# Moving a gate, a memset, a precision split and score products within a fused DeltaNet and forgetting-attention block

## The chip, the cores and the metric

The kernel runs on one core of a Trainium2 chip (trn2). The metric is the device time of one execution in microseconds (us), lower is better. Three runs of the kernel before took 967.72 to 968.24 us, with a median of 967.98 us. TensorE (called PE in the profile), VectorE (DVE), ScalarE (ACT), GpSimd (POOL) and SyncE (SP, which here only issues DMAs) each execute their own program in order. They meet only at semaphores: an instruction says what it waits for, and a later instruction of the same engine cannot pass it.

## The reference

One layer over 1024 tokens of width 1024 with two branches of 8 heads of width 64:

```python
h = rmsnorm(x, norm_w)
proj = h @ w_in            # DeltaNet q,k,v,z,b,a; FoX q,k,v,z,f; two merge gates
y_a = gated_deltanet(...)  # conv, silu, chunks of 64: triangular solve, then a scan over 16 chunks:
    u = w_c - kc_c @ state
    o = qg_c @ state + a_c @ u
    state = state * gl_c + kt_c.T @ u
  y_a = rmsnorm(o, norm_w) * silu(z)
y_b = forgetting_attention(...)  # softmax(q k^T / 8 + c_t - c_s) v, causal
  y_b = rmsnorm(o, on_w) * silu(z)
merged = sigmoid(g_a) * (y_a @ w_up_gdn) + sigmoid(g_b) * (y_b @ w_up_fox)
out = rmsnorm(x + merged @ w_out, final_norm_w)
```

All inputs and outputs are float32.

## The kernel before

Activations are kept transposed, features on partitions and tokens in columns. Every projection has 3 matmuls for each slice of 128 inputs: weights and activations are split into a high and a low part (`w_hi`, `w_lo`, `h_hi`, `h_lo`), and high*high, high*low and low*high are summed in PSUM, 512 columns at a time. ACT makes a high part by a copy, DVE the low part by a subtraction.

The order of the work is written out by hand. On PE, `fill(count)` puts `count` slices (3 matmuls each) of an independent product between the dependent matmuls of a branch, so that PE has work while DVE and ACT prepare the next dependent step. The filled product is itself in order: a new half tile first waits until its PSUM bank has been read (`pj_free`, `up_free`).

The recurrence (first block of the program, `for t in range(NT)`) goes through 8 tiles of 128 tokens, two chunks of 64 each. In every chunk PE does `from_state` (state times keys and queries, waits for `s_done`), `through` (waits for `r_step`, made by DVE) and `from_values`. DVE does `chunk(t, c)`: L908 decays the state, L913 and L917 make the right-hand side that `through` waits for, L919 copies the result, L923 adds it to the state. Beside it runs the z gate of the DeltaNet branch, one of four parts per tile: `z_exp` and `z_sigmoid` on ACT (L675, L679, L681), `z_plus` and `z_gate` on DVE (L929, L933). Part 0 first waits for `z_loaded`: SP brings all four parts of z from DRAM by 8 loads (L435), issued after the stores and loads of the triangular inverse (`tt_scratch`), because the z buffer `zg` holds that matrix until then. The state's start value is set by a memset in L879, ahead of DVE's loop of weight splits, whose last `split_lo` (L132) stands directly ahead of `chunk(0, 0)`.

The attention (second block) goes through 4 pairs of heads p, each in 13 steps: s = 0, and then v = 0 to 11. `max_scores(p, i)` (L2185) makes the scores of 12 pieces i, which `row_max` on DVE (L1897, L1899) turns into the maximum of each query; `turn_max` (L2202) and `spread_max` (L1911) bring the maxima back as a term that `key_scores` (L2216, L2220) adds. ACT's `weights` (L1630) exponentiates, `values` (L2248) multiplies with v. The score products use two pairs of PSUM banks in turn: `unit_free(u)` lets unit u start only when unit u - 2 has been read, by `row_max` or by `weights`. For v < 4, step v has the max pieces 4 + 2v and 5 + 2v. `turn_max(p, 0)` waits for `row_max(p, 3)`, `turn_max(p, 1)` for `row_max(p, 11)`. `out_gate` (L1936) and `add_squares` (L1930) on DVE belong to the output of the pair before; `high_part` (L1582) and `low_part` (L1849) split q and k.

Ahead of pair 0, ACT's order is `sigmoid(0)`, high part of q, `sigmoid(1)`, `split_up_hi(1)`, high part of k. DVE has `normalise(0, 0)`, `gated(0)`, `normalise(0, 1)`, `split_up_lo(1)`, `gated(1)` (L1840, L1871, L1840, L1859, L1871) and then `row_max(0, 0)`. The first `fill` of pair 0 begins with an up product, which waits for the second `up_free`, given by `gated(1)`.

Of the kernel before, what the change touches and what calls it, by code (L numbers as in the profile page):

```python
# [36 lines left out]
def program(nc, x, norm_w, w_in, gate_b, conv_w, a_log, dt_bias, gdn_norm_w, f_bias,  # L37
# [37 lines left out]
    with ctx:  # L75
# [239 lines left out]
        with nc.Block() as block:  # L315
# [166 lines left out]
            def _(act):  # L482
# [212 lines left out]
                        next_hi(n)  # L695

                for t in range(NT):
                    if 0 < t <= PAIRS:
                        z_exp(t - 1)
                    if t:  # L700
                        o_norms(t - 1)
                    if t % 2:
                        spill(halves_in(t)[0])
                    if 0 < t <= PAIRS:
                        z_sigmoid(t - 1)
                    if t % 2 == 0:
                        spill(halves_in(t)[0])
                    act.wait_ge(au_mm, 2 * t + 2)
                    nc.scalar.activation(by_bank(qt[:, :, tok_cols(t)]), o_banks(t)[:, :, 0:2 * P].rearrange("p g (a c) -> p g a c", c=P),
                                         ACT.Copy).then_inc(o_out, 1)  # L710
                    act.wait_ge(o_out, 2 * t + 1)
                    nc.scalar.activation(vt[:, :, tok_cols(t)], qt[:, :, tok_cols(t)], ACT.Square).then_inc(o_out, 1)
                    if t % 2:
                        spill(halves_in(t)[1])
# [5 lines left out]
            def _(dve):  # L720
# [155 lines left out]
                    nc.vector.tensor_tensor(qt[:, :, tok_cols(t)], qt[:, :, tok_cols(t)], er_slot(t),  # L876
                                            ALU.mult).then_inc(qg_done, 1)

                nc.vector.memset(state[:, 0], 0.0).then_inc(s_done, 1)  # L879
                dve.wait_ge(kk_stored[0], 64)  # L880
                dve.wait_ge(kk_stored[1], 64)
                dve.wait_ge(ssq_mm, 2)
# [16 lines left out]
                        scale_q(t)  # L899

                s_dec = state[:, 2]

                def chunk(t, c):
                    x = 2 * t + c
# [41 lines left out]

                for t in range(NT):
                    chunk(t, 0)
                    if 0 < t <= PAIRS:
                        z_plus(t - 1)  # L950
                    if t == 4:
                        split_lo(dve, N_G + 4, (N_G + 4) % 2)
                    if t:
                        o_scale(t - 1)
                    chunk(t, 1)
                    if 0 < t <= PAIRS:
                        z_gate(t - 1)
                    if t in (1, 2, 5, 6):
                        m = N_G + t + (1 if t < 4 else 0)
                        split_lo(dve, m, m % 2)  # L960
                    if t == PAIRS:
                        o_gate(0, t - 1)
                    elif t > PAIRS:
                        o_gate(t - 1, t - 1)
# [439 lines left out]
        with nc.Block() as block:  # L1404
# [150 lines left out]
            def _(act):  # L1555
# [16 lines left out]
                    act.wait_ge(frow_act, 2 * p + 1)  # L1572
                    nc.scalar.activation(rbc[:, 0:HALF], rbc[:, 0:HALF], ACT.Exp, scale=-0.5).then_inc(frow_act, 1)

                def high_part(p, n):

                    for hh in range(2):
                        if p:
                            act.wait_ge(score_mm[hh], SLOTS * p)
                    dst, src = ((q_hi, fq), (k_hi, fk))[n]  # L1580
                    act.wait_ge(f_normed, 2 * p + n + 1)
                    nc.scalar.activation(dst, src, ACT.Copy).then_inc(qk_hi, 1)  # L1582

                def split_w_hi(tile):
                    slot = (N3 + tile) % 2
# [101 lines left out]
                act.wait_ge(c_turned, 1)  # L1687
                nc.scalar.activation(ccol[:, 0:H * NT], side_bank[:, 0:H * NT], ACT.Copy, scale=-1.0).then_inc(const_made, 1)
                sigmoid(0, gate[:, :])
                high_part(0, 0)  # L1690
                sigmoid(1, gate_b1)
                split_up_hi(1)
                high_part(0, 1)
                store_m(0)
                exp_a(2)
                store_m(1)
# [1 line left out]
                for g in range(STEPS + TAIL):  # L1698
                    p, s = divmod(g, PER)
                    v = s - 1  # L1700
                    if g < STEPS and s:
                        weights(p, v)
                        if v == SLOTS - 1 and p + 1 < PAIRS:
                            high_part(p + 1, 0)
                            high_part(p + 1, 1)
                        if v == 0:
                            values_out(p, 1)
                    if s == 0 and p:
# [119 lines left out]
            def _(dve):  # L1828
# [142 lines left out]
                for g in range(STEPS + TAIL):  # L1971
# [4 lines left out]
                    if g >= STEPS:  # L1976
                        if g == STEPS + 1:
                            out_gate(PAIRS - 1, 1)
                            add_squares(2 * PAIRS - 1)
                        if g == STEPS + 3:  # L1980
                            out_y(PAIRS - 1, 1)
                        gate_steps(g)
                    elif s == 0:
                        row_max(p, 0)
                        row_max(p, 1)
                        low_part(p, 0)
                        low_part(p, 1)
                        row_max(p, 2)
                        row_max(p, 3)
                        spread_max(p, 0)  # L1990
                        gate_steps(g)
                    elif v < 4:
                        row_max(p, 4 + 2 * v)
                        if v > 1:
                            add_weights(p, v - 1)
                        row_max(p, 5 + 2 * v)
                        if v == 0 and p:
                            out_gate(p - 1, 1)
                            add_squares(2 * p - 1)
                        if v == 2:  # L2000
                            dve.wait_ge(z_act, 3 * p + 1)
                            nc.vector.tensor_scalar(fv, fv, LN_MAX, 1.0, ALU.min, ALU.add).then_inc(z_step, 1)
                        gate_steps(g)
                        if v == 3:
                            spread_max(p, 1)
                            dve.wait_ge(z_act, 3 * p + 3)
                            nc.vector.scalar_tensor_tensor(fz, fz, fox_nw["o"], fv, ALU.mult, ALU.mult).then_inc(z_step, 1)
                            if p:
                                out_y(p - 1, 1)
                    else:  # L2010
                        if slot(v - 1)[1] and v != 6:
                            if v == 7:
                                add_weights(p, 5)
                            add_weights(p, v - 1)
                        if v == 8:
                            if p + 1 < PAIRS:
                                normalise(p + 1, 0)
                            add_squares(2 * p)
                            out_gate(p, 0)
                        if v == 10:  # L2020
                            if p + 1 < PAIRS:
                                normalise(p + 1, 1)
                            out_y(p, 0)
                        gate_steps(g)
# [70 lines left out]
            def _(pe):  # L2095
# [212 lines left out]
                for p in range(PAIRS):  # L2308
# [5 lines left out]
                    max_scores(p, 1)  # L2314
                    fill(2)
                    max_scores(p, 2)
                    turn_values(p, 0)
                    fill(1)
                    max_scores(p, 3)
                    fill(5)  # L2320
                    turn_max(p, 0)
                    for v in range(4):
                        max_scores(p, 4 + 2 * v)
# [3 lines left out]
                            turn_values(p, 1)  # L2327
                        else:
                            values(p, v - 1)
                        if v == 1 and p:  # L2330
                            square_sums(p - 1, 1)
                        fill(1)
                        max_scores(p, 5 + 2 * v)
                        fill(3)
                    turn_max(p, 1)
                    for v in range(4, SLOTS, 2):
                        if v == 4:
# [93 lines left out]
```

## Time and profile before

| | |
|---|---|
| time, median of 3 | 967.98 us |
| profiled execution | 967.72 us, of which the span shown is 965.9 us |
| PE busy | 934.1 us (97%) |
| DVE busy | 611.2 us (63%) |
| ACT busy | 446.5 us (46%) |
| recurrence, t = 0 to 7 | about 349 to 462 us of the span |
| attention, pairs 0 to 3 | about 488 to 745 us |

A matmul's end is modelled and overlaps the next one's start, so PE looks busy through short waits. The distance between the starts of two neighbouring matmuls tells more than the busy share. Times in the rows below are us from the span's start; a bracket at the end of a row is the idle time ahead of it and what ended it.

### The profile page before, as it was taken

The numbers are of one execution on the slowest core, as the hardware profiler recorded it, in microseconds if no ns is written. First come the engines' busy times: TensorE is split into PE (matmuls) and PEld (weight loads), VectorE is DVE, ScalarE is ACT, GpSimd is POOL, SyncE is SP. The second block draws the span as 40 slices with busy tenths as digits, with TensorE's granted clock in tenths as the row PEclk, the third lists the DMA queues.
The fourth block names the chain that finished last, engine by engine and source line by source line (L and its number), as shares of the span: only waits on it lengthen the run. The fifth ranks groups of instructions, "written<-read, shape, count | busy, mean of one in ns | idle before, by whom it ended". The sixth has DMA issues, their size and how long they took to land.

```text
span 965.9 us, 16052 instructions
## 1 busy us (share of the span) xinstructions
PE 934.1 (97%) x6484; PEld 702.7 (73%) x6484; DVE 611.2 (63%) x981; ACT 446.5 (46%) x778; POOL 19.7 (2%) x28
## 2 busy tenths in 40 slices
PE   4999999999999999999989999999999999999997
PEld 3778787788888876766765665665666888888885
DVE  7387568799999824464476786785773434246252
ACT  7465654533433414532646636456354533334131
POOL 1000002020000000000000000000000000000000
PEclk9999999999999999999999999999999999999999
DMA  8111351249223482322453325225123331223162
GB/s 249 40 45 47 94 174 47 68 156 215 89 89 103 138 244 74 100 67 78 138 178 103 110 98 152 80 97 156 34 66 120 121 110 58 85 109 110 28 199 79
DMA packets 115745, 104.89 MB, mean 109 GB/s; under 512 B 34192, under 2 KB 95760, under 8 KB 115288
## 3 DMA queue, kind: packets, MB, share of 16 engines
q1 hardware_dynamic: 104008, 80.27, 29.8%
q10 hardware_dynamic: 10512, 19.40, 5.5%
q0 software_dynamic: 1152, 4.19, 1.3%
q8 instruction: 52, 0.85, 0.4%
q14 instruction: 21, 0.17, 0.1%
HBM read 76.84 MB, written 27.00 MB: 108 GB/s over the span
## 4 chain that ended last, share of the span: by engine, by line
PE 44%; DVE 4%; ACT 2%; issue 1%; DVEq 0%; ACTq 0%
PE pj L2117 6%; PE pj L2119 5%; PE pj L2118 5%; PE pc L2248 3%; PE pa L2216 3%; PE pa L2185 1%; PE pj L2128 1%; PE pj L2130 1%; PE pj L2129 1%; DVE qk L1849 1%; PE pb L2263 1%; DVE pa L1899 1%; PE pc L2384 1%; PE pc L2383 1%; PE pb L2384 1%
## 5 line engine op out<-in xcount | busy, mean ns | idle before, releaser
L144 PE MATMUL pj<-h_hi,w_hi 128*128 128x512 f32 x504 | 204.2, 405 | 1.4 <-ACT xc L641 0.9
L145 PE MATMUL pj<-h_lo,w_hi 128*128 128x512 f32 x504 | 197.4, 392 | 0.0
L146 PE MATMUL pj<-h_hi,w_lo 128*128 128x512 f32 x504 | 197.1, 391 | 0.0
L144 PEld LDWEIGHTS pj<-h_hi,w_hi 128*128 128x128 f32 x504 | 94.8, 188 | 25.0 <-issue 2.4
L146 PEld LDWEIGHTS pj<-h_hi,w_lo 128*128 128x128 f32 x504 | 94.9, 188 | 20.4
L145 PEld LDWEIGHTS pj<-h_lo,w_hi 128*128 128x128 f32 x504 | 95.0, 188 | 18.0 <-issue 0.2
L2117 PE MATMUL pj<-h_hi,w_hi 128*128 128x512 f32 x248 | 103.2, 416 | 0.3 <-PEq L315 0.3
L2119 PE MATMUL pj<-h_hi,w_lo 128*128 128x512 f32 x248 | 97.0, 391 | 0.0
L2118 PE MATMUL pj<-h_lo,w_hi 128*128 128x512 f32 x248 | 96.8, 390 | 0.0
L641 ACT ACTIVATE xc<-pj 128x512 f32<-128x512 f32 x40 | 24.0, 600 | 108.3 <-PE pj L146 107.8
L2117 PEld LDWEIGHTS pj<-h_hi,w_hi 128*128 128x128 f32 x248 | 46.5, 188 | 22.0 <-issue 12.9
L830 DVE TENSOR_TENSOR zg<-zg,tmp 128x62 f32<-128x62 f32 (+30 forms) x62 | 55.1, 889 | 2.1
L827 DVE TENSOR_TENSOR tmp<-zg 128x62 f32<-128x62 f32 (+30 forms) x62 | 55.1, 888 | 1.7
L132 DVE TENSOR_TENSOR w_lo<-w_raw,w_hi 128x1024 fp32r<-128x1024 f32 x33 | 40.2, 1217 | 24.9 <-ACT w_hi L128 24.8
L2119 PEld LDWEIGHTS pj<-h_hi,w_lo 128*128 128x128 f32 x248 | 46.6, 188 | 10.2
L2118 PEld LDWEIGHTS pj<-h_lo,w_hi 128*128 128x128 f32 x248 | 46.7, 188 | 9.8 <-issue 1.4
L1924 DVE TENSOR_TENSOR fa<-fa 128x512 f32<-128x512 f32 (+3 forms) x80 | 39.1, 527 | 21.3 <-PE pc L2248 13.3
L1630 ACT ACTIVATE fa<-pa,ccol 128x512 f32<-128x512 f32 (+3 forms) x48 | 27.5, 573 | 42.6 <-PE pc L2248 28.5
L801 DVE SCALAR_TENSOR_TENSOR qkv<-xc,cst,qkv 128x1024 f32<-128x1024 f32 x36 | 46.2, 1284 | 1.1
L128 ACT ACTIVATE w_hi<-w_raw 128x1024 fp32r<-128x1024 f32 x33 | 34.9, 1057 | 11.6 <-ACT xc L641 8.3
L2248 PE MATMUL pc<-fa,rv 128*64 128x512 f32 (+3 forms) x192 | 37.9, 500 | 0.0
L1598 ACT ACTIVATE gates<-pj,ngb 128x512 f32<-128x512 f32 x16 | 10.9, 685 | 58.3 <-PE pj L2119 58.3
(355 smaller groups left out, 1840.2 us busy)
## 6 DMA issues: line engine op xcount, KB each, us to landing
w_raw<-in_w_in SPq DMA_DIRECT2D x48, 512.0 KB, 4.4
fox_scratch<-xc ACTq DMA_DIRECT2D x40, 256.0 KB, 2.8
qkv<-in_x SPq DMA_DIRECT2D x8, 512.0 KB, 6.5
fa<-rows_scratch POOLq DMA_DIRECT2D x8, 512.0 KB, 5.0
rv<-fr_scratch SPq DMA_DIRECT2D x16, 256.0 KB, 4.0
ma<-m_scratch SPq DMA_DIRECT2D x8, 512.0 KB, 4.1
rv<-in_w_out SPq DMA_DIRECT2D x8, 512.0 KB, 3.7
w_raw<-in_x SPq DMA_DIRECT2D x8, 512.0 KB, 4.5
```

The source lines that it names most:

```text
L132: nc.vector.tensor_tensor(w_lo[:, slot], w_raw[:, slot], w_hi[:, slot].bitcast(F32), ALU.subtract).then_inc(w_ready, 1)
L144: nc.tensor.matmul(o, w_hi[:, slot, k], h_hi[:, k, cols], start=(k == 0), stop=False)
L145: nc.tensor.matmul(o, w_hi[:, slot, k], h_lo[:, k, cols], start=False, stop=False)
L146: last = nc.tensor.matmul(o, w_lo[:, slot, k], h_hi[:, k, cols], start=False, stop=(k == KT - 1))
L801: nc.vector.scalar_tensor_tensor(y, src, tap, y, ALU.mult, ALU.add).then_inc(conv_step, 1)
L827: nc.vector.tensor_tensor(part, tm[:, j:j + 1, j + 1:C].broadcast_to([P, j, w]), tm[:, 0:j, j:j + 1].broadcast_to([P, j, w]), ALU.mult).th ...
L830: nc.vector.tensor_tensor(tm[:, 0:j, j + 1:C], tm[:, 0:j, j + 1:C], part, ALU.add).then_inc(m_step, 1)
L1924: nc.vector.tensor_tensor(total[h][hh][:, cols], total[h][hh][:, cols], weight[v % 2][hh][:, cols], ALU.add).then_inc(acc_done, 1)
L2117: nc.tensor.matmul(o, w_hi[:, n % 2, k], h_hi[:, k, cols], start=(k == 0), stop=False)
L2118: nc.tensor.matmul(o, w_hi[:, n % 2, k], h_lo[:, k, cols], start=False, stop=False)
L2119: last = nc.tensor.matmul(o, w_lo[:, n % 2, k], h_hi[:, k, cols], start=False, stop=(k == KT - 1))
L2248: last = nc.tensor.matmul(pv_bank[head_rows(hh), cols], v_tok[:, j, head_rows(hh)], src[:, cols], start=(j == 0), stop=(j == 4 * h + 3), s ...
```

## The change

Five edits, all of order; no arithmetic is added or removed.

1. The four parts of the DeltaNet z gate (ACT: `z_exp`, `z_sigmoid`; DVE: `z_plus`, `z_gate`) stand at t = 0 to 3 of the recurrence and no longer at t = 1 to 4.
2. The memset of the state stands behind DVE's loop of splits, directly ahead of `chunk(0, 0)`.
3. ACT splits q and k together (`high_parts`): for pair 0 both stand ahead of `sigmoid(1)` and `split_up_hi(1)`. For the later pairs the order is the same as before.
4. DVE's `out_gate(p - 1, 1)` stands in step s = 0 behind the low parts, ahead of `row_max(p, 2)`, and no longer in step v = 0 behind `row_max(p, 5)`.
5. PE: `max_scores(p, 3)` stands directly behind `max_scores(p, 2)`, and `max_scores(p, 5 + 2v)` directly behind `values`; the fills that stood ahead of them are merged into the fills behind them.

```diff
@@ scalar, recurrence
                 for t in range(NT):
-                    if 0 < t <= PAIRS:
-                        z_exp(t - 1)
+                    if t < PAIRS:
+                        z_exp(t)
                     if t:
                         o_norms(t - 1)
                     if t % 2:
                         spill(halves_in(t)[0])
-                    if 0 < t <= PAIRS:
-                        z_sigmoid(t - 1)
+                    if t < PAIRS:
+                        z_sigmoid(t)
@@ vector, ahead of and in the recurrence
-                nc.vector.memset(state[:, 0], 0.0).then_inc(s_done, 1)
                 dve.wait_ge(kk_stored[0], 64)
...
                 s_dec = state[:, 2]
+                nc.vector.memset(state[:, 0], 0.0).then_inc(s_done, 1)
...
                     chunk(t, 0)
-                    if 0 < t <= PAIRS:
-                        z_plus(t - 1)
+                    if t < PAIRS:
+                        z_plus(t)
...
                     chunk(t, 1)
-                    if 0 < t <= PAIRS:
-                        z_gate(t - 1)
+                    if t < PAIRS:
+                        z_gate(t)
@@ scalar, attention
                 sigmoid(0, gate[:, :])
-                high_part(0, 0)
+                high_parts(0)
                 sigmoid(1, gate_b1)
                 split_up_hi(1)
-                high_part(0, 1)
@@ vector, attention
                         low_part(p, 0)
                         low_part(p, 1)
+                        if p:
+                            out_gate(p - 1, 1)
                         row_max(p, 2)
...
                         if v == 0 and p:
-                            out_gate(p - 1, 1)
                             add_squares(2 * p - 1)
@@ tensor, attention
                     fill(2)
                     max_scores(p, 2)
+                    max_scores(p, 3)
                     turn_values(p, 0)
-                    fill(1)
-                    max_scores(p, 3)
-                    fill(5)
+                    fill(6)
...
                             values(p, v - 1)
+                        max_scores(p, 5 + 2 * v)
                         if v == 1 and p:
                             square_sums(p - 1, 1)
-                        fill(1)
-                        max_scores(p, 5 + 2 * v)
-                        fill(3)
+                        fill(4)
```

## Rows read from the trace of the kernel before

**Rows 1.** Waits of PE: line, what it waited for, us, times, longest.
```profile
PE pb L2202 <- issue: 5.3, 5, 1.4
PE pb L1137 <- DVE qkv L917: 2.1, 2, 1.8
```
**Rows 2.** Tile zg, its last two loads: issue times, then issue to landing.
```profile
L435 SPq DMA_DIRECT2D zg<-fox_scratch x2: 596/596/597, 353.5 to 354.2; - x2
DMA to landing us min/median/max: 8.6/9.5/10.5
```
**Rows 3.** Timeline, SP, ACT, DVE and PE around the recurrence's second chunk.
```profile
361.70 2.60 SPq L422 DMA_DIRECT2D tmp<-tt_scratch  x4
...
365.15 1.04 ACT L675 ACTIVATE ebuf<-zg 128x1024 f32<-128x1024 f32 x1
...
371.56 0.69 DVE L929 TENSOR_SCALAR ebuf<-ebuf 128x1024 f32<-128x1024 f32 x1
...
360.16 0.43 DVE L917 TENSOR_TENSOR qkv<-qkv,mq 128x256 f32<-128x256 f32 x1
...
361.18 0.46 PE L1137 MATMUL pb<-qkv,tmp 64*64 64x64 f32 x16
```
**Rows 4.** Timeline, DVE and PE around the recurrence's first chunk.
```profile
351.44 1.23 DVE L132 TENSOR_TENSOR w_lo<-w_raw,w_hi 128x1024 fp32r<-128x1024 f32 x1 [9.05 <-ACT w_hi L128]
352.59 0.42 DVE L908 TENSOR_TENSOR state<-state,gl 128x256 f32<-128x256 f32 x1
...
353.94 0.46 PE L1137 MATMUL pb<-qkv,tmp 64*64 64x64 f32 x16 [1.79 <-DVE qkv L917]
```
**Rows 5.** The memset of the state, by its line.
```profile
L879 DVE MEMSET state<- x1: 272/272/272, 195.0 to 195.0; 128x256 f32 x1
```
**Rows 6.** Windows: us, busy time and count of PE, PEld, DVE, ACT, POOL, clock, DMA.
```profile
354.00:359.00 5.00, 5.00 (x61) 3.38 (x61) 1.27 (x3) 0.00 (x0) 0.00 (x0) 0.66 1.04 280
...
547.00:560.00 13.00, 11.32 (x57) 7.13 (x56) 9.93 (x29) 6.03 (x11) 0.00 (x0) 1.00 0.43 136
```
**Rows 7.** Timeline, ACT and DVE ahead of pair 0.
```profile
484.34 0.61 ACT L1602 ACTIVATE fa<-fa 128x512 f32<-128x512 f32 x1
...
485.52 0.62 ACT L1594 ACTIVATE up_hi<-up_raw 128x512 fp32r<-128x512 f32 x1
...
486.04 1.05 ACT L1582 ACTIVATE qk<-fk 128x1024 fp32r<-128x1024 f32 x1
...
484.73 1.28 DVE L1840 SCALAR_TENSOR_TENSOR fk<-w_raw,vecs,rv 128x1024 f32<-128x1024 f32 x1
486.17 0.69 DVE L1859 TENSOR_TENSOR up_lo<-up_raw,up_hi 128x512 fp32r<-128x512 f32 x1 [0.17 <-ACT up_hi L1594]
487.99 0.69 DVE L1871 TENSOR_TENSOR fa<-pj,fa 128x512 f32<-128x512 f32 x1 [1.12 <-PE pj L2130]
```
**Rows 8.** Timeline, step s = 0 of pair 1, and DVE's out_gate in step v = 0.
```profile
551.24 0.30 DVE L1897 TENSOR_TENSOR pa<-pa,maskr 128x128 f32<-128x128 f32 x1 [1.53 <-PE pb L2185]
...
559.68 0.14 DVE L1899 DVE_READ_ACCUMULATOR2_ANT mcol<- 128x1 f32 x1
...
559.92 0.46 PE L2202 MATMUL pb<-ident,mcol 128*128 128x128 f32 x2 [1.35 <-issue]
...
564.84 0.69 DVE L1936 TENSOR_TENSOR fa<-fa 128x512 f32<-128x512 f32 x1
```
**Rows 9.** Timeline, PE and DVE in steps v = 0 and v = 2 of pair 1.
```profile
562.23 0.48 PE L2128 MATMUL pj<-ya_hi,up_hi 128*128 128x512 f32 x1
...
563.16 0.29 PE L2185 MATMUL pa<-qk 64*128 64x128 f32 x1
...
562.87 0.14 DVE L1899 DVE_READ_ACCUMULATOR2_ANT mpart<- 128x1 f32 x1
...
574.12 0.50 PE L2117 MATMUL pj<-h_hi,w_hi 128*128 128x512 f32 x1
...
574.18 0.14 DVE L1899 DVE_READ_ACCUMULATOR2_ANT mpart<- 128x1 f32 x1
```

More of the change, by code:

```diff
@@ L1573, in row_norms, with high_parts @@
                     nc.scalar.activation(rbc[:, 0:HALF], rbc[:, 0:HALF], ACT.Exp, scale=-0.5).then_inc(frow_act, 1)
-                def high_part(p, n):
+                def high_parts(p):
                     for hh in range(2):
@@ L1579, in high_part @@
                             act.wait_ge(score_mm[hh], SLOTS * p)
-                    dst, src = ((q_hi, fq), (k_hi, fk))[n]
-                    act.wait_ge(f_normed, 2 * p + n + 1)
-                    nc.scalar.activation(dst, src, ACT.Copy).then_inc(qk_hi, 1)
+                    for n, (dst, src) in enumerate(((q_hi, fq), (k_hi, fk))):
+                        act.wait_ge(f_normed, 2 * p + n + 1)
+                        nc.scalar.activation(dst, src, ACT.Copy).then_inc(qk_hi, 1)
                 def split_w_hi(tile):
@@ L1703, in _ @@
                         if v == SLOTS - 1 and p + 1 < PAIRS:
-                            high_part(p + 1, 0)
-                            high_part(p + 1, 1)
+                            high_parts(p + 1)
                         if v == 0:
```

## The prediction

> **What bounds the kernel now.** Read the waits of PE first. PE is busy nearly all the time, so a change of order can bring at most the idle time, and its few waits are named: five for `turn_max`, up to 1.4 us each, and one of 1.8 us for DVE's L917 in the recurrence's first chunk, with 0.3 us more in another [rows 1]. Then read the timelines at those places. What decides here is no engine's load but where an instruction stands in its queue: the fills ahead of a dependent matmul are the cover for DVE's or ACT's work, and a wait that is met early stops everything behind it. So each edit is costed by two clocks, when PE arrives and when the value is there.
>
> **Edit 1, the z gate one tile earlier.** `z_exp(0)` now stands at t = 0 and waits for all eight loads of `zg`. The last two were issued at 353.5 and 354.2 and took 8.6 and 10.5 us [rows 2]: they landed at about 362.1 and 364.7. Before, nothing waited, since ACT began this exponential at 365.15 [rows 3]. After, ACT stands at it from about 351.4, and behind it on DVE stands `z_plus(0)`, ahead of `chunk(0, 1)`, whose L917 ended at 360.6 and let PE start `through` at 361.18 [rows 3].
> The last load: it overlapped the loads of `tt_scratch` issued at 361.70 [rows 3] and a store of z's neighbour tile. Both come later after the change (the first waits for `through(0, 1)`, the second stands on ACT behind `z_exp(0)`), so the last landing should come earlier, by the 1 us at which loads land one behind the other: 363.1. The bounds are 362.1 and 364.7. By the Trainium skill (SBUF — State Buffer, "Can I just issue two DMAs to hit both halves?") transfers of different issuers land on the same 16 engines and serialize, which also speaks for 363.1; if they did not disturb each other, 364.7 would stand and the sum would be 1.6 us more.
> From there: ACT's exponential 1.04, handing over 0.1, `z_plus` 0.69 less the 0.08 by which neighbours on DVE overlap (351.44 + 1.23 against 352.59 [rows 4]) = 0.61, then L908, L913 and L917 until PE starts, which took 353.94 - 352.59 = 1.35 [rows 4]. Together 3.1, so `through(0, 1)` starts at 366.2 and no longer at 361.18: **+5.0 us** (bounds 4.0 and 6.6). PE can't use the time, its fills stand behind the wait. ACT's spill and output copy come late too, but what waits for them on PE stands behind its `through`, which is as late itself.
>
> **Edit 2, the memset.** It took 0.27 us [rows 5] and nobody waited. Now it comes after the split that ends at 352.59 [rows 4], and `from_state(0, 0)`, which had run before that split, can start at 353.0. `through(0, 0)` has 2.2 us of PE work ahead of it and starts at 355.2 instead of 353.94 [rows 4]. By itself that is +1.3. It is hidden here: the stop of edit 1 sets when `through(0, 1)` starts, and PE arrives there at 355.2 + (361.18 - 353.94) = 362.4 at the latest [rows 3, 4], before 366.2. Taken: 0.
>
> **The clock.** Between 354 and 359 the mean granted clock was 0.66 [rows 6], that is 0.34 x 5 / 0.5 = 3.4 us at the lower level of 1.2 GHz. It fell after the 1.8 us wait with only 64-column matmuls around it. This loss of about 1.7 at most lies before 361.18 and so under the new stop. But the new stop of 366.2 - 362.4 = 3.8 us or more will make the clock fall again, and then PE goes on slowly behind it. Taken: **+1.5 us** (0 to 1.7, by where the stop ends). By the Trainium skill (TensorE: Matmul & The Clock Gate, Part 1) idleness throttles and activity releases; the penalty is half of the throttled time, which by these rows would be 1.7 and the sum 0.2 more.
> At t = 4, where the z gate is gone, DVE comes 0.6 us sooner and the wait of 0.3 [rows 1] goes: **-0.3**. At t = 1 to 3 the same work stands as before. Edits 1 and 2 with the clock: **+6.2 us**.
>
> **Edit 3, both high parts ahead of sigmoid(1).** The high part of k waits for `normalise(0, 1)`, which ends on DVE at 484.73 + 1.28 = 486.0 [rows 7]. Before, ACT used that time for `sigmoid(1)` from 484.34 to 485.52 and for `up_hi` [rows 7]. After: k's part 486.0 to 487.0, `sigmoid(1)` 1.2, `up_hi` 0.62, so 488.8; DVE then needs `up_lo`, 0.69 [rows 7], and `gated(1)` starts at 489.5 and not at 487.99. The first fill of pair 0 and the whole chain of maxima stand behind `gated(1)`, and `turn_max(0, 0)` is one of the five waits of rows 1, so this arrives in full: **+1.5 us** (bounds 1.0 and 1.6, by how much of ACT's time overlaps). Pairs 1 to 3 have the same order as before: 0.
>
> **Edit 4, out_gate in step s = 0.** From 551.24 DVE runs without a pause until 559.82, and PE's `turn_max` at 559.92 had idled 1.35 for it [rows 8]. `out_gate` takes 0.69 - 0.08 = 0.61 [rows 8, 4] and is now put into this chain, in three pairs: **+1.8 us**. Its own operands are ready by 551, so it adds no wait. Where it stood, DVE comes 0.6 sooner to `row_max(p, 6)`; that pays for edit 5 (below).
>
> **Edit 5, score products ahead of the fills.** What it gains: three matmuls of a fill of one took 563.16 - 562.23 = 0.93 [rows 9], at 0.23 from start to start 0.69 of them work, so each separate fill costs about 0.2 us of switching. 20 of them vanish: up to -4.0. What it costs is the cover.
> In s = 0 `max_scores(p, 3)` now waits 0.8 for `row_max(p, 1)`, but this and the 0.2 gained both lie before the `turn_max` that waits for DVE [rows 8]: 0.
> In v = 0, `max_scores(p, 5)` needs the bank that `row_max(p, 4)` frees at 562.87 + 0.14 = 563.0; PE now arrives at 562.23, where the fill stood, and can start at 563.1, as before at 563.16 [rows 9]. The fill is still to be done behind it, 0.69: +0.6. In pairs 0 and 3 DVE is 0.25 us sooner relative to PE: +0.45. Together +2.1.
> In v = 1 PE has the long `values` ahead, and with `out_gate` gone `row_max(p, 6)` is just done in time: -0.2 in each pair. In pair 2 DVE stands there for ACT's gate; a wait of 0.4 instead. Together -0.4.
> In v = 2 `row_max(p, 8)` ends at 574.18 + 0.14 = 574.3, PE arrives at 574.12 where the fill stood [rows 9]: a wait of 0.3 against 0.2 gained, +0.1. In v = 3 PE's work is shorter by one block of 128 keys while DVE's is not: a wait of 0.5 in place of 0.2, and DVE's end, which set `turn_max(p, 1)` before, comes earlier by 0.4; I take +0.15. Both in four pairs: +1.0.
> Edit 5: -0.4 + 2.1 + 1.0 = **+2.7 us**. Bounds: -4.0 if the waits were all absorbed, +4.3 if every merge cost as in v = 0 and pair 2.
>
> **Sum.** 6.2 + 1.5 + 1.8 + 2.7 = +12.2. From the profiled execution, 967.72 (span 965.9 and 1.8 around it), that is 979.9; it stands 0.3 below the median of 967.98. I forecast 979.9.
>
> **Rivals.**
> *The merges pay.* DVE was waiting for PE in most of the v steps, so `row_max` may run ahead and meet the new waits; then edit 5 is worth -3 or -4 and edits 1 to 4 remain, +9.5 - 3.5 = +6: 973.7. Against it: within v = 0 and v = 2 the bank's release and the arrival are both in rows 9, and the release depends on the piece ahead, not on how early DVE was. 0.11.
> *The clock falls at more places.* TensorE waits now at `gated(1)`, at `max_scores(p, 3)` and longer at `turn_max`. Two to four more falls at 1.5 each: 983 to 986. For it: one wait of 1.8 was enough. Against it: with a wait of 1.35 in it the stretch 547 to 560 had a clock of 1.00 [rows 6], and so after all five waits of rows 1. The Trainium skill (same page, HAM oscillation) has kernels in which repeated waits for data throttle the array each time; that would give this result. 0.12.
> *Not slower.* The loads of `zg` land before DVE reaches `z_plus(0)`. It decides at 361.18 less the 3.1 from landing to `through`, 358.1. Then edit 1 costs nothing and brings 0.3, edit 2 costs 1.3, edits 3 and 4 cost 3.3, and the merges, meeting an earlier DVE, bring their 4.0: +0.3, 968.0. For it: only that loads can land sooner. Against it: the last was issued at 354.2, neither load of rows 2 took under 8.6, and the queue was full (DMA share 1.04 [rows 6]). 0.05.
> *The change does less than it says*: the z gate at t = 0 is held up, but PE's stop is partly filled since its banks had fallen behind anyhow; then half of edit 1 stays, 976.5. 0.07.
>
> **How the numbers follow.** The forecast has 0.65 and by the bounds of its terms spans about 976.5 to 983.5; with part of the two neighbours the range 974.5 to 984.5 holds at least 8 in 10. Within 0.2% (1.9 us, what a measurement can tell) is 966.1 to 969.9. Faster 0.03, same 0.04, slower 0.93.
>
> **What would show it.** Edit 1: ACT's first `ebuf<-zg` starts at the landing, near 363, DVE's L929 behind it, and PE idles 3 to 5 us ahead of the second L1137; wrong if that wait is under 2 us. Edit 2: the memset near 352.6 and a wait ahead of L1123. Clock: a stretch at half level near 366 to 370. Edit 3: the waits before the first fill of pair 0 grow by 1.4, `turn_max(0, 0)` by 1.5 relative to its stage. Edit 4: `turn_max` waits 2.8 us in pairs 1 to 3 (0.6 of DVE, the rest because PE arrives earlier). Edit 5: L2185 waits for L1899 in v = 0, 2 and 3; each pair's v = 0 to 3 is longer by 0.6 to 0.8. The forecast is wrong if the attention (488 to 745) as a whole gets shorter.

## The result and the profile after

The changed kernel took 982.37 us (median of 4 runs, 981.04 to 984.55), the kernel before beside it 967.85 us (965.99 to 968.24). The ratio is 1.0156, with an interval of 1.0132 to 1.018. The change costs 14.5 us, where 12.2 were forecast. The profiled execution took 982.88 us with a span of 981.1, which is 15.2 more than the span before. Its mean granted clock was 0.984, where the four timed executions had 0.990 to 0.993 and the profiled one of the kernel before 0.995. By (0.990 - 0.984) x 981 / 0.5 = 12 and (0.993 - 0.984) x 981 / 0.5 = 18 it spent some 12 to 18 us more at the lower level of the clock than they did, and yet took no longer. So the falls of the clock that are counted below in its trace are those of one execution; how far they are shared by the others is seen in the experiments. The page of the profile after shows the same work:

```profile
span 981.1 us, 16049 instructions
...
PE 938.6 (96%) x6484; PEld 710.2 (72%) x6484; DVE 611.4 (62%) x981; ACT 446.9 (46%) x778; POOL 19.7 (2%) x28
```

DVE's and ACT's busy time moved by 0.2 and 0.4 us, so the time went into waits and into the clock. The waits of PE (line, what it waited for; us, times, longest), to be held against [rows 1]; L1137 and L1123 are `through` and `from_state`, L2184 `max_scores`, L2201 `turn_max`, L2127 the first matmul of an up slice:

```profile
PE pa L2184 <- DVE mpart L1897: 5.9, 12, 1.1
PE pb L2201 <- issue: 3.7, 3, 1.2
PE pb L1137 <- DVE qkv L917: 3.2, 1, 3.2
PE pb L1123 <- DVE state L901: 3.1, 1, 3.1
...
PE pa L2184 <- DVE mcol L1897: 2.5, 3, 0.8
...
PE pj L2127 <- DVE fa L1869: 1.9, 1, 1.9
```

L1123 and the wait of L2184 for `mcol` are new, and that of L2184 for `mpart` was 0.2 us and that of L2127 0.4. Twelve short waits of L2184 for `mpart` stand where fills stood before: in v = 2 and 3 of all four pairs, in v = 0 of pairs 0, 1 and 3, and in pair 2 in v = 1 in its place. `turn_max` waits less in all than before, though DVE's chain ahead of it is longer.

Where the first stop comes from is read in the timelines of ACT, DVE and PE (start, duration, line, tiles; in brackets the idle time ahead and what ended it). They answer to [rows 3, 4]:

```profile
364.84 1.06 ACT L675 ACTIVATE ebuf<-zg 128x1024 f32<-128x1024 f32 x1 [12.25 <-DMA zg<-fox_scratch]
...
352.62 1.23 DVE L132 TENSOR_TENSOR w_lo<-w_raw,w_hi 128x1024 fp32r<-128x1024 f32 x1 [9.06 <-ACT w_hi L128]
353.85 0.27 DVE L901 MEMSET state<- 128x256 f32 x1
354.16 0.42 DVE L908 TENSOR_TENSOR state<-state,gl 128x256 f32<-128x256 f32 x1
...
365.93 0.69 DVE L929 TENSOR_SCALAR ebuf<-ebuf 128x1024 f32<-128x1024 f32 x1 [4.51 <-ACT ebuf L675]
366.54 0.42 DVE L908 TENSOR_TENSOR state<-state,gl 128x256 f32<-128x256 f32 x1
...
367.33 0.43 DVE L917 TENSOR_TENSOR qkv<-qkv,mq 128x256 f32<-128x256 f32 x1
...
354.18 0.36 PE L1123 MATMUL pb<-state,qkv 64*64 64x64 f32 x1 [3.07 <-DVE state L901]
...
367.90 0.49 PE L1137 MATMUL pb<-qkv,tmp 64*64 64x64 f32 x8 [3.17 <-DVE qkv L917]
```

ACT stands 12.25 us at the exponential. The chain of the stop is whole in these rows: landing, L675, L929, L908, L917, `through`. The other new stop is the memset: PE waits 3.07 us ahead of `from_state`. Windows of the changed kernel (us; busy time and count of PE, PEld, DVE, ACT, POOL; granted clock; DMA share; GB/s) show what PE did then, to be held against [rows 6]:

```profile
350.00:355.00 5.00, 1.93 (x37) 1.39 (x36) 1.92 (x3) 1.65 (x2) 0.00 (x0) 0.83 0.83 209
355.00:362.00 7.00, 7.00 (x74) 4.80 (x70) 1.69 (x4) 0.00 (x0) 0.00 (x0) 0.64 1.04 247
362.00:366.00 4.00, 2.73 (x41) 1.69 (x39) 0.07 (x1) 1.06 (x1) 0.00 (x0) 1.00 0.98 197
366.00:375.00 9.00, 7.10 (x63) 5.40 (x63) 4.10 (x8) 4.53 (x6) 0.00 (x0) 0.62 0.23 63
...
500.00:507.00 7.00, 6.95 (x20) 4.69 (x19) 6.79 (x21) 0.60 (x1) 0.00 (x0) 0.51 0.54 178
```

(1 - 0.83) x 5 / 0.5 = 1.7 and (1 - 0.64) x 7 / 0.5 = 5.0: 6.7 us at 1.2 GHz around the first chunk, where there were 3.4 before. At the end of the second stop and behind it, it is (1 - 0.62) x 9 / 0.5 = 6.8 us, and 6.9 in pair 0 by the last row.

The difference of the two spans, stretch by stretch, by the starts of the same instructions in both traces (us):

| stretch | before | after | difference |
|---|---|---|---|
| start of the kernel to the end of the projections that stand ahead of the recurrence | | | +1.2 |
| from there to the last output of the recurrence | | | +7.7 |
| last output to `turn_max(0, 0)` | 35.72 | 38.70 | +3.0 |
| v = 0 to 3, pair 0 / 1 / 2 / 3 | 22.22 / 23.14 / 23.35 / 23.12 | 22.74 / 23.89 / 24.34 / 23.57 | +2.7 |
| `turn_max(p, 1)` to `turn_max(p + 1, 0)`, p = 0 / 1 / 2 | 40.44 / 40.10 / 39.38 | 40.97 / 39.79 / 39.87 | +0.7 |
| the rest | | | -0.1 |

The first +1.2 is not the change: near 20 us the clock was low for 6.8 us in this execution and for 3.4 us in the one before, ahead of any edit, and the experiments below show both lengths with unchanged code there.

### The profile page after: what moved, and what is told of

Same layout as the page of the kernel before. It is cut to its first block, busy times and chain, and to the rows that moved or that the text cites. A ratio compares the mean times of both kernels' runs of the same rounds, so it can differ in the third digit from the quotient of the medians.

```text
span 981.1 us, 16049 instructions
## 1 busy us (share of the span) xinstructions
PE 938.6 (96%) x6484; PEld 710.2 (72%) x6484; DVE 611.4 (62%) x981; ACT 446.9 (46%) x778; POOL 19.7 (2%) x28
## 4 chain that ended last, share of the span: by engine, by line
PE 42%; DVE 5%; issue 2%; ACT 2%; DVEq 0%; ACTq 0%
PE pj L2116 5%; PE pj L2118 5%; PE pj L2117 5%; PE pc L2247 3%; PE pa L2215 2%; PE pa L2184 1%; PE pj L2127 1%; PE pj L2129 1%; PE pj L2128 1%; DVE pa L1897 1%; PE pb L2273 1%; PE pb L2262 1%; PE pc L2381 1%; PE pb L2381 1%; PE pa L2381 1%
```

## The experiments

All times are medians, with their range, and the median of the kernel before on the same chip. Each experiment applies to the kernel before only what its diff shows, where nothing else is said.

### The z gate by itself

```diff
-                    if 0 < t <= PAIRS:
-                        z_exp(t - 1)
+                    if t < PAIRS:
+                        z_exp(t)
```
and the same for `z_sigmoid`, `z_plus` and `z_gate`.

> The kernel before with edit 1 alone (z gate at t = 0 to 3). Theory: ACT waits for the last of the eight loads of zg, DVE stands behind it and PE behind DVE ahead of the second chunk's through; +5.5 us of waiting as the changed kernel's trace has it, 1.0 to 2.5 us for the clock that falls behind the stop, -0.3 at t = 4: +6 to +8 us, nearly the whole of the recurrence's share (7.7) although the memset stands where it was. Rival: edits 1 and 2 add up, then this shows about 1.3 us less than 7.7. Rival: the stop is filled, then under +3.

Measured 975.89 us (975.12 to 978.85, 5 runs) against 967.0: **+8.9 us**, ratio 1.01 (1.0085 to 1.0114). This one edit is more than half of the change. Timelines of ACT and PE, and windows of this kernel:

```profile
364.51 1.06 ACT L675 ACTIVATE ebuf<-zg 128x1024 f32<-128x1024 f32 x1 [13.08 <-DMA zg<-fox_scratch]
...
367.56 0.44 PE L1137 MATMUL pb<-qkv,tmp 64*64 64x64 f32 x5 [6.28 <-DVE qkv L917]
```

```profile
362.00:366.00 4.00, 0.00 (x0) 0.00 (x0) 0.40 (x1) 1.06 (x1) 0.00 (x0) 0.96 0.85 165
365.00:373.00 8.00, 5.43 (x57) 4.11 (x58) 2.95 (x7) 3.83 (x6) 0.00 (x0) 0.57 0.26 73
```

PE ran nothing from 362 to 366, and then (1 - 0.57) x 8 / 0.5 = 6.9 us of the following stretch at the lower level. The load landed near 364.4, close to the forecast's upper bound of 364.7. `through(0, 1)` is 6.4 us late (367.56 against 361.18 [rows 3]), the distance from it to the next `through` grew from 8.00 to 10.06, and the end of the recurrence came back by 0.3: 6.4 + 2.1 - 0.3 = 8.1 by the unrounded starts.

### The z gate, waiting for its own loads only

```diff
-                        sp.dma_start(zg[...], fox_dram[...]).then_inc(z_loaded, 16)
+                        sp.dma_start(zg[...], fox_dram[...]).then_inc(z_loaded if p else z_first, 16)
...
-                    act.wait_ge(z_loaded, 32 * PAIRS)
+                    if p:
+                        act.wait_ge(z_loaded, 32 * (PAIRS - 1))
+                    else:
+                        act.wait_ge(z_first, 32)
```
on top of the z gate's move: part 0 waits for two loads and not for eight.

> Edit 1 alone again, but the two loads of z's first part have a semaphore of their own, so that z_exp(0) waits for these two only, which landed 8 us ahead of the last. Theory: no stop at t = 0, the 0.3 us at t = 4 gained: -0.5 to +0.3 us. Rival (the gate's own 4 us of ACT and DVE work at t = 0 is what delays PE, not the landing): +1 to +3 us.

Measured 968.16 us (966.67 to 969.93, 11 runs) against 967.0: +1.2, ratio 1.0014 (1.0003 to 1.0024). The timeline of ACT:

```profile
358.27 1.06 ACT L679 ACTIVATE ebuf<-zg 128x1024 f32<-128x1024 f32 x1 [6.91 <-DMA zg<-fox_scratch]
```

and `through(0, 1)` starts at 361.33. So the gate's place at t = 0 costs nearly nothing; what costs is that its first part waits for all eight loads. With all eight it starts 364.51 - 358.27 = 6.24 us later. In the trace of the z gate by itself the loads land 1.1 to 1.3 us apart, though they were issued 0.6 to 0.7 us apart, and the last at 364.5. The Trainium skill states (SBUF — State Buffer, "Can I just issue two DMAs to hit both halves?") that two transfers under way together serialize on the same engines, and these landings agree. So each further load that is waited for costs a little over 1 us here. The remaining +1.2 isn't explained: in the profiled execution the recurrence ended 0.3 us sooner than before, and the span was 964.9.

### The memset by itself

```diff
-                nc.vector.memset(state[:, 0], 0.0).then_inc(s_done, 1)
                 dve.wait_ge(kk_stored[0], 64)
...
                 s_dec = state[:, 2]
+                nc.vector.memset(state[:, 0], 0.0).then_inc(s_done, 1)
```

> The kernel before with edit 2 alone (memset of the state directly ahead of chunk(0, 0)). Theory: from_state(0, 0) starts 3.1 us later, through(0, 0) 1.3 us later; the clock falls behind the stop and stays low for 3.4 or 6.8 us: +1.3 to +3 us. Together with edit 1 it is hidden: the changed kernel lost no more in the recurrence (7.7 us) than edit 1 alone did (8.1). Rival: PE had the 1.8 us wait there anyway, 0.

Measured 968.69 us (966.54 to 970.57, 12 runs) against 967.9: +0.8, ratio 1.0012 (1.0 to 1.0023). DVE and the clock of this kernel, timeline and window:

```profile
352.69 0.27 DVE L901 MEMSET state<- 128x256 f32 x1
```

```profile
352.00:359.00 7.00, 5.98 (x57) 4.11 (x57) 2.66 (x6) 0.00 (x0) 0.00 (x0) 0.51 1.07 282
```

`through(0, 0)` came 3.0 us later (356.94 against 353.94 [rows 4]) and not 1.3, since the clock was low for 6.9 us behind the wait of 3.1. `through(0, 1)` came 2.3 later, 363.5. In the changed kernel that is still ahead of the z gate's stop, and its whole recurrence is no longer (+7.7) than with the z gate alone (+8.1). Beside edit 1 the memset costs nothing that these traces show. By itself its price varies with the clock. Of the 12 executions, three had a mean granted clock of 0.997 and took 966.54 to 967.17 us, three had 0.995 and took 967.76 to 968.11, and six, the profiled one among them (969.35), had 0.992 to 0.994 and took 969.26 to 970.57.

### Both high parts ahead of sigmoid(1)

```diff
                 high_part(0, 0)
+                high_part(0, 1)
                 sigmoid(1, gate_b1)
                 split_up_hi(1)
-                high_part(0, 1)
```

> The kernel before with edit 3 alone (both high parts ahead of sigmoid(1)). Theory: gated(1) 1.5 us later, and all of it reaches turn_max(0, 0): +1.5 us; +3.0 if the clock falls there too, as in the changed kernel's trace. Rival: PE's and DVE's slack in step s = 0 takes it, 0.

Measured 968.75 us (966.68 to 969.71, 11 runs) against 967.0: **+1.7 us**, ratio 1.0018 (1.0009 to 1.0027). The timelines of ACT and DVE answer row for row to [rows 7]:

```profile
486.09 1.06 ACT L1582 ACTIVATE qk<-fk 128x1024 fp32r<-128x1024 f32 x1 [1.60 <-DVE fk L1840]
...
488.24 0.61 ACT L1594 ACTIVATE up_hi<-up_raw 128x512 fp32r<-128x512 f32 x1
...
489.50 0.68 DVE L1871 TENSOR_TENSOR fa<-pj,fa 128x512 f32<-128x512 f32 x1
```

ACT idles 1.60 us for k, the cover that `sigmoid(1)` had, and `gated(1)` starts at 489.50, as forecast. `turn_max(0, 0)` is 1.6 us later against its stage (37.33 against 35.72).

### out_gate by itself

```diff
                         low_part(p, 1)
+                        if p:
+                            out_gate(p - 1, 1)
                         row_max(p, 2)
...
                         if v == 0 and p:
-                            out_gate(p - 1, 1)
                             add_squares(2 * p - 1)
```

> The kernel before with edit 4 alone (out_gate in step s = 0). Theory: 0.5 to 0.6 us later turn_max(p, 0) in three pairs, and nothing given back, since in step v = 1 PE reaches max_scores(p, 7) behind a fill: +1.4 to +1.8 us. Rival: DVE's slack takes it, 0.

Measured 972.05 us (970.26 to 972.82, 6 runs) against 967.9: **+4.1 us**, ratio 1.004 (1.0025 to 1.0054), where the forecast had 1.8 for it. `turn_max` of this kernel, in PE's timeline for pairs 1, 2 and 3, and windows behind the last two:

```profile
561.66 0.46 PE L2203 MATMUL pb<-ident,mcol 128*128 128x128 f32 x2 [1.96 <-issue]
...
624.78 0.46 PE L2203 MATMUL pb<-ident,mcol 128*128 128x128 f32 x2 [1.94 <-issue]
...
689.45 0.35 PE L2203 MATMUL pb<-ident,mcol 128*128 128x128 f32 x1 [1.94 <-issue]
```

```profile
625.00:631.00 6.00, 6.00 (x31) 4.49 (x31) 2.70 (x9) 1.75 (x3) 0.00 (x0) 0.72 0.18 70
688.00:696.00 8.00, 6.55 (x32) 5.00 (x33) 5.01 (x18) 2.90 (x5) 0.00 (x0) 0.79 0.06 22
```

The wait grew from 1.35 to 1.96, just the 0.61 of `out_gate`. But behind it the clock fell in pairs 2 and 3, (1 - 0.72) x 6 / 0.5 = 3.4 us each, and there v = 0 to 3 took 24.62 and 24.64 us and not 23.35 and 23.12: +2.8 in all. This is the rival of the clock that falls at more places. The Trainium skill (TensorE: Matmul & The Clock Gate, HAM oscillation) has a kernel whose waits for data, 3 to 5 us long, throttle the array every time; here waits of 1.94 to 1.96 us did so in two of the three pairs.

### The merged score products by themselves

```diff
                     max_scores(p, 2)
+                    max_scores(p, 3)
                     turn_values(p, 0)
-                    fill(1)
-                    max_scores(p, 3)
-                    fill(5)
+                    fill(6)
...
+                        max_scores(p, 5 + 2 * v)
                         if v == 1 and p:
                             square_sums(p - 1, 1)
-                        fill(1)
-                        max_scores(p, 5 + 2 * v)
-                        fill(3)
+                        fill(4)
```

> The kernel before with edit 5 alone (score products ahead of the fills, out_gate left in v = 0). Theory: v = 0 to 3 of each pair longer by 0.5 to 1.0 us as in the changed kernel, and v = 1 waits for row_max(p, 6), which stands behind out_gate: +3 to +4 us. Rival (out_gate cost 1.5 of the +5.1 of edits 4 and 5 together and gave nothing back): +3.6. Rival (merges pay): -1 to -4.

Measured 970.59 us (968.24 to 972.17, 12 runs) against 967.9: **+2.7 us**, ratio 1.0029 (1.0019 to 1.0039). The rival in which the merges pay is out. Waits of PE in this kernel:

```profile
PE pa L2185 <- DVE mpart L1899: 6.1, 12, 1.3
PE pa L2185 <- DVE mcol L1899: 3.2, 4, 0.9
PE pb L2202 <- issue: 2.5, 4, 0.6
```

6.1 us of waits in v = 0 to 3 stand against the 16 separate fills that are gone there. In s = 0 the wait of `max_scores(p, 3)` and that of `turn_max` share the idle time that stood ahead of `turn_max` alone: 3.2 + 2.5 against 5.3.

### out_gate and the merges together

> The kernel before with edits 4 and 5 together (out_gate in step s = 0, score products ahead of the fills). Theory: +1.8 for out_gate in three pairs, +2.7 for the merges, -0.8 for a wait in pair 1 that had gone in the changed kernel: +3.4 to +4.5 us. Rival (the merges pay with their 0.2 us of switching each): -1 to -2 us.

Measured 972.08 us (970.68 to 973.24, 5 runs) against 967.0: **+5.1 us**, ratio 1.0054 (1.004 to 1.0067). The parts alone gave 4.1 + 2.7 = 6.8. The clock accounts for the difference as far as these runs show. The row of `turn_max` in pair 1 and the waits:

```profile
562.08 0.35 PE L2203 MATMUL pb<-ident,mcol 128*128 128x128 f32 x1 [1.24 <-issue]
```

```profile
PE pb L2203 <- issue: 4.3, 4, 1.2
PE pa L2186 <- DVE mcol L1899: 3.2, 4, 0.8
```

With the merges the stop in s = 0 comes in two pieces of 0.8 and 1.2 us with score products between, and the clock fell in none of the pairs. All executions point the same way: the mean granted clock was 0.994 to 0.996 in all five of this kernel and 0.989 to 0.993 in all six of `out_gate` by itself.

### Edit 3 with the merge of s = 0

The profiled changed kernel lost 3.0 us on the way to `turn_max(0, 0)`, twice what edit 3 should cost. This run asks whether edits 3 and 5 meet there.

```diff
                 high_part(0, 0)
+                high_part(0, 1)
                 sigmoid(1, gate_b1)
...
                     max_scores(p, 2)
+                    max_scores(p, 3)
                     turn_values(p, 0)
-                    fill(1)
-                    max_scores(p, 3)
-                    fill(5)
+                    fill(6)
```

> The kernel before with edit 3 and of edit 5 only the s = 0 part (max_scores(p, 3) ahead of turn_values and the fill). Theory: edit 3 alone gave +1.7; with max_scores(0, 3) first, PE has one more wait close behind the one for gated(1), the clock stays low for 6.8 in place of 3.4 us, and turn_max(0, 0) comes 3.0 later in place of 1.6: +3.0 us. Rival (the two edits don't meet, the clock's behaviour there was chance): +1.7.

Measured 969.45 us (966.73 to 972.4, 12 runs) against 967.8: +1.6, ratio 1.0018 (1.0005 to 1.003), and the stage took 37.12 us, 1.4 more than before and not 3.0. In this trace they don't meet. But the times spread more widely than with edit 3 alone, and the two executions with the lowest granted clocks, 0.989 and 0.991, took the longest, 972.4 and 971.5 us. Whether the merge makes a longer fall more frequent stays open.

### The changed kernel, with part 0's own loads

The changed kernel, with the semaphore of the second experiment.

> The changed kernel with one thing more: the two loads of z's first part have a semaphore of their own, and z_exp(0) waits for these alone. Theory: of the changed kernel's 14.5 us the wait for the last load of zg and the clock fall behind it go, some 8, and the memset's 1 to 2, hidden before, comes out: -6 to -7.5 us against the changed kernel, +7 to +8.5 against the one before. Rival (the landing is not what PE waited for): no gain.

Measured 975.37 us (973.52 to 976.54, 6 runs) against 967.8: +7.6, ratio 1.0077 (1.0064 to 1.0091). Without edit 1's stop the rest should cost 1.2 (the moved gate without its stop) + 0.8 + 1.7 + 5.1 = 8.8. The interval of the measurement is 6.2 to 8.8, so the edits add up within the noise, with nothing to spare. The way to `turn_max(0, 0)` took 37.11 us here, with all five edits in it and no fall of the clock, so the other 1.6 us of the changed kernel's 3.0 go with its low stretch of 6.9 us there. The stop that it followed stands in all kernels with edit 3 (PE's timeline, changed kernel):

```profile
498.96 0.50 PE L2127 MATMUL pj<-ya_hi,up_hi 128*128 128x512 f32 x1 [1.87 <-DVE fa L1869]
```

Behind it the clock was low for 3.4 us in the kernel with edit 3 alone and in the one with the merge of s = 0, for 6.9 in the changed kernel, and not at all here. What decides between these wasn't found. The memset's stop stands here too, with another outcome than in the kernel with edit 2 alone (PE's timeline and a window of this kernel):

```profile
352.92 0.27 PE L1127 MATMUL pb<-state,qkv 64*64 64x64 f32 x1 [3.06 <-DVE state L905]
```

```profile
352.00:359.00 7.00, 6.08 (x91) 4.34 (x92) 2.90 (x8) 1.06 (x1) 0.00 (x0) 0.76 1.07 279
```

Behind the same 3.1 us of waiting the clock was low for 3.4 us and not 6.9, and `through(0, 0)` came 2.1 us late (356.01) and not 3.0.

### The other way: DVE's last split behind the right-hand side

The z gate and the memset both make the first chunk's L917 later. This experiment makes it earlier: in the kernel before, the last weight split stands ahead of the first chunk, and PE waits 1.79 for what is behind it [rows 4].

```diff
-                    if n > N_Z:
+                    if N_Z < n < N_G - 1:
                         split_lo(dve, n + 2, n % 2)
...
                     nc.vector.tensor_tensor(values, values, from_keys, ALU.subtract).then_inc(r_step, 1)
+                    if x == 0:
+                        split_lo(dve, N_G + 1, (N_G + 1) % 2)
```

> The kernel before, with DVE's last weight split moved from ahead of chunk(0, 0) to behind its L917. Theory: where one instruction stands in DVE's queue made the 1.8 us wait ahead of the first through, and the wait made the clock fall for 3.4 us: both go, -2.5 to -3.5 us. Rival (the clock falls there anyway, because of the 64-column matmuls): -1.8. Rival (the split's late end holds back SP's next weight load and PE): 0 or slower.

Measured 964.31 us (963.55 to 966.41, 10 runs) against 967.9: **-3.6 us**, ratio 0.9969 (0.9959 to 0.9979). DVE's timeline and a window:

```profile
351.14 0.42 DVE L917 TENSOR_TENSOR qkv<-qkv,mq 128x256 f32<-128x256 f32 x1
351.51 1.23 DVE L132 TENSOR_TENSOR w_lo<-w_raw,w_hi 128x1024 fp32r<-128x1024 f32 x1
```

```profile
354.00:359.00 5.00, 5.00 (x69) 3.65 (x64) 2.12 (x5) 0.60 (x1) 0.00 (x0) 1.00 1.07 256
```

The wait of 1.79 is gone (the first `through` starts 1.85 sooner), and with it the low clock of [rows 6], 1.00 in place of 0.66: the way from the first `through` to the second took 5.73 us and not 7.24. Nearly half of the gain is the clock.

### The same, and low_part behind row_max in s = 0

On top of the experiment before:

```diff
                         low_part(p, 0)
-                        low_part(p, 1)
                         row_max(p, 2)
                         row_max(p, 3)
+                        low_part(p, 1)
```

> The kernel before with the late weight split (-3.0 us alone) and, in step s = 0 of each pair, DVE's low part of k moved behind row_max(p, 3). Theory: turn_max(p, 0) comes 1.15 us sooner, the low part and spread_max follow while PE does turn_max and max_scores(p, 4), and key_scores(p, 0) then waits for the lift 0.5 to 0.6 us sooner than before: another -2 to -3 us in four pairs, -5 to -6 in all. Rival (key_scores(p, 0) now waits for the low part as long as turn_max waited before): -3.0 as the split alone.

Measured 962.0 us (960.76 to 962.11, 5 runs) against 967.8: **-5.8 us**, ratio 0.9938 (0.9925 to 0.9952). Waits of PE:

```profile
PE pa L2218 <- DVE qk L1851: 0.9, 4, 0.2
...
PE pb L2204 <- issue: 0.8, 4, 0.2
```

`turn_max` waits 0.8 us in all and not 5.3 [rows 1], and `key_scores`, which needs the low part, 0.9. It is the fastest version, and in s = 0 it is edit 4 turned around: work that nobody waits for there goes behind the maxima and not ahead of them. The span is 2.8 us shorter than with the split alone, of the 4.5 that left `turn_max`: 0.9 came back as the wait of `key_scores`, and 0.8 isn't accounted for.

## Why the prediction was right and where it was off

The sign, the path of edit 1's stop and the range held. What missed: the landing by 0.5 us, the length of the low clock, the memset's size by itself, the wait of `turn_max` with edit 4, and what pair 2 does in edit 5. The misses went both ways.

**Edit 1, the stop (+5.0).** The chain from the landing to `through` was right, and the landing was late: the two traces give 364.84 and 364.51 for ACT's start behind it. In the changed kernel, less the 1.2 by which everything ahead was late, that is a landing of 363.6, and by itself 364.4, where 363.1 was taken. The overlap with the `tt_scratch` loads did fall away. In the kernel before, the last landing is 2.6 us behind the one ahead of it [rows 2], in both kernels with the stop 1.3; these are the last three loads with the z gate alone:

```profile
L435 SPq DMA_DIRECT2D zg<-fox_scratch x3: 596/597/597, 353.2 to 354.5; - x3
DMA to landing us min/median/max: 8.7/9.3/10.0
```

They landed at 361.9, 363.2 and 364.5. What was left of the error is that this gap is 1.3 and not 1.0, and that in this trace the loads were issued 0.3 to 0.4 us later than before and the last but one took 9.3 us and not 8.6. `through(0, 1)` came 5.5 (366.7 against 361.18, with the same 1.2 taken off) and 6.4 us late. From landing to `through` it took 3.1 as worked out.

**The clock (+1.5).** This is the step that was mis-sized. The low stretch was taken as 3.4 us long, as in [rows 6], and it lasted 6.8 behind the stop. Its loss in the trace is the distance from the second to the third `through`, 10.46 us in the changed kernel and 10.06 with the z gate alone against 8.00: +2.5 and +2.1. The Trainium skill (TensorE: Matmul & The Clock Gate, Part 1) puts the penalty at half of the throttled time, which would be 3.4; the trace shows less, since the clock had already fallen while PE still stood in the stop:

```profile
366.00:367.90 1.90, 0.00 (x0) 0.03 (x1) 1.72 (x4) 1.21 (x2) 0.00 (x0) 0.74 0.04 8
367.90:375.00 7.10, 7.10 (x63) 5.37 (x63) 2.38 (x4) 3.32 (x5) 0.00 (x0) 0.59 0.27 77
```

Of the 6.8 us, (1 - 0.74) x 1.9 / 0.5 = 1.0 passed before `through` started, and half of the other 5.8 is 2.9, against 2.5 lost. Together with the stop, edit 1 cost +7.7 in the changed kernel's trace and +8.9 in the timed runs of edit 1 alone, against 6.2.

**t = 4 (-0.3)**: right in both traces (92.02 us from the third `through` to the last output and not 92.36).

**Edit 2 (0, hidden).** Hidden, as said: the arrival at 363.5 of the kernel with edit 2 alone is before 366.7. Its size by itself was wrong in the first chunk, 3.0 and not 1.3 us, because a fall of the clock behind the new wait was left out; `through(0, 1)` made up 0.7 of it. With the shorter fall of the changed kernel with part 0's own loads it was 2.1. The span of its trace was 1.7 longer, while the timed runs have +0.8: the profiled execution was among the six with the lowest clock, and three others lost nothing.

**Edit 3 (+1.5)**: 1.5 us in the timeline, +1.7 timed. That the clock falls behind its stop was named as a rival and given nothing in the sum. It did in three of four traces. A fall of 3.4 us cost next to nothing there (37.33 and 37.12 us with it, 37.11 without), the one of 6.9 in the changed kernel's trace 1.6.

**Edit 4 (+1.8).** By itself it measured +4.1: 1.8 of DVE's work, and on top of it the falls of the clock (2.8 in its trace). In the changed kernel the step that failed is the one on which the forecast wanted `turn_max` to wait 2.8 us: the waits were 1.2, with 0.8 ahead of `max_scores(p, 3)` beside them, 2.0 in all. Edit 5 in the same step splits the stop, and in the traces with both edits the clock fell behind none of these waits. The three stretches from `turn_max(p, 1)` to `turn_max(p + 1, 0)` grew by 0.7 us in all. But the first trace had a wait of 0.7 for `add_squares` there (`PE pb L2274 <- DVE usq L1930: 0.7, 1, 0.7` among PE's waits), which the traces of edits 1, 2 and 3 alone, with unchanged code in the attention, don't have; it wanders. Without it edit 4 is +1.4 here, and as much by the trace of edits 4 and 5 together (1.7, plus this 0.7, less a wait of 1.0 of the same kind in that trace).

**Edit 5 (+2.7)**: +2.7 in the trace, +2.7 timed alone. Its waits in pair 1, v = 0, 2 and 3, and in pair 2, v = 1, in PE's timeline of the changed kernel:

```profile
576.03 0.30 PE L2184 MATMUL pa<-qk 64*128 64x128 f32 x1 [0.71 <-DVE mpart L1897]
...
587.89 0.41 PE L2184 MATMUL pa<-qk 64*128 64x384 f32 x1 [0.28 <-DVE mpart L1897]
...
593.38 0.47 PE L2184 MATMUL pa<-qk 64*128 64x512 f32 x1 [0.53 <-DVE mpart L1897]
...
645.68 0.35 PE L2184 MATMUL pa<-qk 64*128 64x256 f32 x1 [1.05 <-DVE mpart L1897]
```

Those of pair 1 were forecast at 0.8 (the bank free at 563.0, PE there at 562.23 [rows 9]), 0.3 and 0.5. The lengthening of a pair, forecast at 0.6 to 0.8, was 0.5, 0.75, 1.0 and 0.45: the mean held, the spread was wider. Pair 2 went another way than forecast: no wait in v = 0, and 1.05 us and not 0.4 in v = 1. By the starts of `key_scores` and `turn_max` in both traces, v = 0 grew by 1.7 in the four pairs (2.1 forecast), v = 1 by 0.1 (-0.4 forecast), v = 2 and 3 by 0.9 (1.0 forecast). That the sum is right to 0.1 us is luck: two errors of about half a microsecond cancel. What made it right elsewhere was asking in every v when the bank comes free and when PE arrives, and not how much idle time DVE has.

**The rest.** +1.2 of the trace's 15.2 lies ahead of all edits, in the length of a low stretch near the start. Timed, the parts sum to 8.9 + 0 + 1.7 + 5.1 = 15.7 against 14.5 measured (medians; the interval of the whole is 12.8 to 17.4).

## What to carry to other kernels

Price an early wait by the latest thing that it waits for and by everything queued behind it on every engine: here one semaphore for eight loads turned a nearly free move into 8.9 us, and a semaphore for the two loads needed gave nearly all of it back. When a stop of the matmul engine is new or grows, allow for a slow stretch behind it, as a range that starts at nothing, since the same stop had different stretches here, and look at whether the same idle time can be had in two pieces with work between. The place to look for gains is the reverse: work without a near reader that stands ahead of an instruction that PE is known to wait for.

## What the runs showed of the hardware

- The stretches at the lower clock were 3.4 or 6.8 us long, at the same place in the code too: near the start of the kernel 3.4 in some executions and 6.8 in others. In the recurrence it was 3.4 behind the stop of 1.79 us, and 6.7 to 6.9 around those of 3.07 to 6.28 us in the changed kernel and in those with edit 1 or edit 2 alone. In the changed kernel with part 0's own loads it was 3.4 behind a stop of 3.06 us.
- Stops of nearly the same length don't have the same result. Behind waits of 1.94 to 1.96 us the clock fell in two of three places, behind one of 1.87 in three of four kernels, for 3.4 us twice and 6.8 once; in the kernel before, with waits of up to 1.35 in the attention, it fell nowhere there.
- The granted clock of whole executions of one kernel differed, and with it the time: with the memset alone, 0.997 went with 966.5 to 967.2 us and 0.992 to 0.994 with 969.3 to 970.6.
- Eight loads of 256 KB that were issued 0.6 to 0.7 us apart landed 1.1 to 1.3 us apart in the changed kernel and in the one with edit 1 alone, and the last took 9.4 and 10.0 us. Where other loads were issued at 361.7 to 361.8, before it had landed, it came 2.6 and 2.8 us behind the one ahead of it.
